# Neighbourhood attention: where GpSimd makes the eight pieces of the distance table

**Trace summary.** One profiled execution on the slowest core, in us unless ns is written; L12 is line 12 of the kernel. 1 busy time (PEld: TensorE's weight loads), 2 busy tenths in 40 slices (PEclk: granted clock), 3 DMA queues, 4 the chain that ended last, 5 costly groups with the idle time before them and its releaser, 6 DMA issues. The chain is left out here.

```text
span 3195.2 us, 49478 instructions
## 1 busy us (share of the span) xinstructions
PE 2960.6 (93%) x18187; PEld 2532.1 (79%) x18187; DVE 1602.6 (50%) x2954; ACT 1313.9 (41%) x1861; POOL 866.0 (27%) x825
## 2 busy tenths in 40 slices
PE   6999999599699999969997699999999999999698
PEld 5888888599477777757776499999999999999586
DVE  5111111387677777754444645555555555556244
ACT  4000000377577777762222334443434344444232
POOL 2321120432477777752212201100000010000100
PEclk9999999799899999989998899999999999999899
DMA  5322121554644444423334356666666666666342
GB/s 155 92 82 76 62 74 50 130 148 123 202 157 156 149 145 135 140 84 99 130 106 156 109 193 204 217 218 206 193 214 210 203 209 225 204 196 224 112 139 86
DMA packets 311642, 480.35 MB, mean 150 GB/s; under 512 B 50884, under 2 KB 239420, under 8 KB 302524
## 3 DMA queue, kind: packets, MB, share of 16 engines
q1 hardware_dynamic: 276944, 438.79, 42.1%
q0 software_dynamic: 9216, 33.56, 4.5%
q10 hardware_dynamic: 25324, 5.97, 0.9%
HBM read 385.41 MB, written 92.84 MB: 150 GB/s over the span
## 5 line engine op out<-in xcount | busy, mean ns | idle before, releaser
L2232 DVE TENSOR_TENSOR ex_w_lo<-gate_w_st,ex_w_hi 128x2048 fp32r<-128x2048 f32 x192 | 440.0, 2293 | 348.3 <-ACT ex_w_hi L2168 348.3
L2333 PE MATMUL ex_gu_ps<-ex_xt_hi,ex_w_hi 128*128 128x256 f32 x2048 | 574.3, 280 | 16.1 <-PE ex_y_ps L2354 11.3
L2334 PE MATMUL ex_gu_ps<-ex_xt_lo,ex_w_hi 128*128 128x256 f32 x2048 | 573.5, 280 | 0.0
L2335 PE MATMUL ex_gu_ps<-ex_xt_hi,ex_w_lo 128*128 128x256 f32 x2048 | 573.4, 280 | 0.0
L2168 ACT ACTIVATE ex_w_hi<-gate_w_st 128x2048 fp32r<-128x2048 f32 x192 | 367.4, 1915 | 319.2 <-PE ex_y_ps L2354 173.6
L2333 PEld LDWEIGHTS ex_gu_ps<-ex_xt_hi,ex_w_hi 128*128 128x128 f32 x2048 | 386.2, 189 | 22.9 <-issue 22.9
L2334 PEld LDWEIGHTS ex_gu_ps<-ex_xt_lo,ex_w_hi 128*128 128x128 f32 x2048 | 386.1, 189 | 0.0
L2335 PEld LDWEIGHTS ex_gu_ps<-ex_xt_hi,ex_w_lo 128*128 128x128 f32 x2048 | 386.1, 189 | 0.0
L429 PE MATMUL pr_out<-pr_h_hi,pr_w_all 128*128 128x512 f32 x1024 | 321.2, 393 | 14.1 <-DVE pr_h_lo L350 8.2
L1194 DVE CUSTOM_DVE_ANT_0 df_probs<-df_s_ps,df_bias,df_nmax 128x512 f32<-128x512 f32 x384 | 272.1, 747 | 96.4 <-issue 95.8
L2153 POOL DMA_INDIRECT h_res<-ex_y,ex_tokens_out x32 | 51.1, 1596 | 984.1 <-DVE ex_y L2265 937.0
(11 more groups left out here) (271 smaller groups left out, 5603.4 us busy)
## 6 DMA issues: line engine op xcount, KB each, us to landing
gate_w_st<-in_w_gate SPq DMA_DIRECT2D x64, 1024.0 KB, 5.2
gate_w_st<-in_w_up SPq DMA_DIRECT2D x64, 1024.0 KB, 5.4
gate_w_st<-in_w_down SPq DMA_DIRECT2D x64, 1024.0 KB, 4.9
df_bias<-alibi SPq DMA_DIRECT2D x63, 1024.0 KB, 5.2
feat_t<-pr_stage SPq DMA_DIRECT2D x64, 256.0 KB, 2.4
pr_wst<-in_w_in SPq DMA_DIRECT2D x12, 1024.0 KB, 6.3
pr_xt<-in_x SPq DMA_DIRECT2D x16, 512.0 KB, 4.1
v_tok<-pr_stage SPq DMA_DIRECT2D x32, 256.0 KB, 2.0
```

The lines of the kernel that those rows point to most:

```text
L2232: dve.tensor_tensor(w_lo[r][:, :], w_st[r][:, :], w_hi[r][:, :].bitcast(F32), ALU.subtract).then_inc(wlo_ready, 1)
L2333: pe.matmul(dst, hi[:, k, cols], xt_hi[:, k, :], start=(k == 0), stop=False)
L2334: pe.matmul(dst, hi[:, k, cols], xt_lo[:, k, :], start=False, stop=False)
L2335: mm = pe.matmul(dst, lo[:, k, cols], xt_hi[:, k, :], start=False, stop=(k == KB - 1))
```

**Starting point.**

| what | value |
|---|---|
| time, median of 3 | 3198.28 us |
| time of the profiled execution | 3197.15 us |
| its span | 3195.2 us |
| busy in the span: PE, DVE, ACT, POOL | 2960.6, 1602.6, 1313.9, 866.0 us |
| PE busy from 575 to 598 us | 3.93 us of 23.00 |
| PE busy from 626 to 637 us | 2.39 us of 11.00 |
| PE busy from 661 to 713 us | 50.41 us of 52.00 |

**Reference program.**

```python
def neighbourhood_attention(q, k, v, rpb):        # in reference(): 32 rows of 64 tokens, 8 heads of 64
    def row(r):
        rs = jnp.clip(r - kh // 2, 0, rows - kh)
        ...
        s = jnp.einsum('bnqhd,brnjhd->bhnqrj', q_r, k_b).astype(jnp.float32)
        s = jnp.where(mask, s + bias[None], -jnp.inf)
        pr = jax.nn.softmax(s, axis=(-2, -1))
        o = jnp.einsum('bhnqrj,brnjhd->bnqhd', pr.astype(v.dtype), v_b)

def differential_attention(q, k, v, lam, slopes):
    def block(args):
        s = jnp.einsum('bqhcd,bkhcd->bhcqk', q_i, k).astype(jnp.float32)
        dist = jnp.abs(qpos[:, None] - kpos[None, :])
        s = s - slopes[:, None, None, None] * dist
```

**Patch.** The eight iotas leave the loop over the units. They are now issued one after another, ahead of `inside_rows(0)` and `queries(0, 1)`, as soon as the small masks are ready. What each writes, the absolute values on ScalarE and the scalings on GpSimd stay as they were.

```diff
             pool.wait_ge(masked, 5)
             pool.wait_ge(own_ready, 3)
+            for i in range(PARTS):
+                pool.iota(dist[:, i * PART:(i + 1) * PART], pattern=[[-1, PART]], base=SEQ - P - i * PART,
+                          channel_multiplier=1, allow_small_or_imprecise_dtypes=True).then_inc(dist_made, 1)
             inside_rows(0)
             queries(0, 1)
...
                 i = n % UNITS
-                if h == 0 and i % 3 == 0 and i // 3 < PARTS:
-                    i = i // 3
-                    pool.iota(dist[:, i * PART:(i + 1) * PART], pattern=[[-1, PART]], base=SEQ - P - i * PART,
-                              channel_multiplier=1, allow_small_or_imprecise_dtypes=True).then_inc(dist_made, 1)
-                elif h == 0 and i % 3 == 2 and i // 3 < PARTS:
+                if h == 0 and i % 3 == 2 and i // 3 < PARTS:
                     alibi_part(0, i // 3)
                 elif h >= 1 and i < PARTS:
                     alibi_part(h, i)
```

**Outcome.** The kernel needs nearly the same time, 0.49% less.

The changed kernel took 3182.27 us (median of 5, 3181.13 to 3187.8) beside 3198.4 us before (3198.18 to 3201.72): a ratio of 0.9951, 95% interval 0.9936 to 0.9965, 16.1 us faster. Its profiled execution took 3181.13 us.

What follows compares the result with a forecast made beforehand. The prediction took one chain through ScalarE, exponentials and absolute values in one queue, to bound the stage. Gains of 4 and 10.4 us sum to 14.4 us, so 3198.3 becomes 3183.9; forecast 3184 us, 8 in 10 between 3179 and 3189.

Steps and rivals of the forecast that it cites:

- The iotas cost nothing: On GpSimd: eight iotas of 0.53 us, 4.3 us in all, fit into its 5.92 us idle before its first large operation.
- The way to end slower: Iotas delay inside table and splits by 4.3 us, the same units stop, TensorE's clock drops later: about 3203 us; slower, chance 0.01.
- The first wait is not won whole, because V lands late: At the first step, unit 0's product needs V and can start at about 596 us: 4 us gained, not 11.5.
- The second wait is won whole: At step 19, ScalarE's whole 10.40 us wait for the seventh iota, behind pair 1's splits and inside table, goes.
- two side effects: VectorE's low parts slowed beside GpSimd's splits, and a slow TensorE restart saved, were taken to cancel; no sizes given.
- The later pairs move up as they stand: After the two waits, the later pairs, and all behind the stage, move up unchanged.

**Why the prediction was right.**

**The main cause.** ScalarE runs one queue, in which the absolute values of the distance table stand between the exponentials of the units. Before the change it stood twice for an iota (the GpSimd operation that writes a piece of that table) that was behind long query splits on GpSimd: 11.50 us for the first piece and 10.40 us for the seventh. With all iotas made early both waits are gone, and the stage takes 207.2 us instead of 221.0 us. Each wait was shown by itself: with only the first six iotas early a wait of 10.3 us for the seventh piece stayed and the stage gained 3.1 us; with all eight made at once but behind the first splits, an 11.7 us wait for the first piece stayed and the stage gained 10.2 us.

**The time.** Forecast 3184 us (3179 to 3189), measured 3182.27 us. The sum was 4 us for the first wait and 10.4 us for the second, 14.4 us for the stage; it gained 13.8 us, 3.1 and 11.5 us less 0.8 us given back later. The other 2.3 us of the measured difference lie outside the stage, in code that did not change and whose time scattered over 7.7 us among six traces. Both waits were named and nearly all of the stage's gain comes from them; that the time is within 2 us of the forecast is luck in part, since one term was 0.9 us high, the other 1.1 us low, and the scatter outside the stage is larger than either.

**The iotas cost nothing: right.** Eight took 4.03 us (the forecast had 4.3 us from 0.53 us each, which makes 4.2), in an idle time of GpSimd of 5.92 us of which 1.60 us is left. The inside table (the masked bias table, GpSimd's first large operation) began 8.2 us into the stage instead of 8.4 us. The way to end slower, iotas that delay the table and the splits by 4.3 us and a lower clock for the denser work, did not come: the splits waited 2.98 us for their own load after the table, and the mean granted clock was 0.962 against 0.963 before, 1.00 in both from 1837 to 2940 us.

**The first wait is not won whole, because V lands late: right, its size a little high.** The forecast let the first product with V start at about 596 us and took 4 us from it; the product started at 597.56 us, and the stage gained 3.1 us up to unit 20. Of the 1.56 us between the two starts, 0.75 us is that the stage itself began later in that trace; the other 0.8 us is what the stage's gain lacks. The forecast took the end of traffic for the moment at which V can be used: in the changed kernel traffic ended between 595.75 and 597.00 us, and the product began 0.56 to 1.8 us after that. When the changed kernel ran again, V released the product another 0.9 us later into the stage, and the gain up to unit 20 was 2.4 us. The Trainium skill, "DMA: Bandwidth & Descriptors", "Anatomy of one DMA — SWDGE (gpsimd) path", puts most of a DMA's fixed cost of about 2 us into the receipt of the last write, ahead of the semaphore. The gap here does not contradict that, though these loads are issued by SyncE and the section is on another path; no run here shows in which part of the chain the gap arises. That V was the cap was shown by awaiting it block by block, with a semaphore for each column block: the stage then took 201.2 us, 6.0 us less.

**The second wait is won whole: right in kind, 1.1 us low in size.** The forecast took the 10.4 us that ScalarE waited and let two side effects cancel, low parts of the queries (the remainders that VectorE writes behind GpSimd's splits) slowed beside GpSimd and a slow restart of TensorE that is saved. A unit is a block of 64 queries; pair 0 has units 0 to 31, pair 1 units 32 to 63. The time between VectorE's bias operations of two units, in us, shows where the gain lies:

| units | before | after | gain |
|---|---|---|---|
| 20 to 22 | 14.45 | 4.05 | 10.40 |
| 22 to 25 | 4.41 | 3.87 | 0.54 |
| 25 to 27 | 3.33 | 4.55 | -1.22 |
| 27 to 30 | 7.04 | 5.26 | 1.78 |

The first line is the wait, with the slow restart in it. Before, TensorE stood 9.51 us and was then granted a clock of 0.50 from 638 to 640 us (the 1.2 GHz level), where the same score product took 0.64 us instead of 0.41. TensorE's timeline before:

```profile
637.90 0.90 PE L842 MATMUL na_t_ps<-na_ident,na_probs 128*128 128x128 f32 x3 [9.51 <-ACT na_probs L727]
...
639.74 0.64 PE L832 MATMUL na_s_ps<-na_k_hi,na_q_hi 128*128 128x352 f32 x1
```

and TensorE's timeline after, at a granted clock of 1.00:

```profile
626.82 0.41 PE L831 MATMUL na_s_ps<-na_k_hi,na_q_hi 128*128 128x352 f32 x1
```

How much of the 10.40 us is the restart is not separated by any run. The second line was not traced to a cause. The third is the slowing that the forecast let go: the inside table of pair 1 (632.31 to 634.34 us after) now runs beside VectorE's low parts and holds one pair of pieces for 1.88 us instead of 0.59 us.

The fourth line is the term that was left out, a collision that moved away. Before, GpSimd scaled the distance table for pair 1 from 649.68 to 655.76 us, just while VectorE wrote the low parts of pair 1's later queries. That scaling waits for the store of the table of pair 0, so its place does not follow the units: the units moved up by 13.8 us at unit 30, the scaling by 6.2 us. Timelines of GpSimd and VectorE before:

```profile
649.68 6.08 POOL L662 TENSOR_SCALAR na_dist<-na_dist 128x496 f32<-128x496 f32 x8 [6.35 <-DMA alibi<-na_dist]
...
649.83 1.73 DVE L762 SCALAR_TENSOR_TENSOR na_q_lo<-na_q_st,na_own,na_q_hi 128x384 fp32r<-128x384 f32 x2
...
652.16 1.71 DVE L762 SCALAR_TENSOR_TENSOR na_q_lo<-na_q_st,na_own,na_q_hi 128x384 fp32r<-128x384 f32 x2
...
654.46 1.71 DVE L762 SCALAR_TENSOR_TENSOR na_q_lo<-na_q_st,na_own,na_q_hi 128x384 fp32r<-128x384 f32 x2
```

and after, where the scaling comes behind them all (the last ends at 642.3 us):

```profile
637.76 1.12 DVE L761 SCALAR_TENSOR_TENSOR na_q_lo<-na_q_st,na_own,na_q_hi 128x384 fp32r<-128x384 f32 x2
...
643.44 4.60 POOL L662 TENSOR_SCALAR na_dist<-na_dist 128x496 f32<-128x496 f32 x8 [7.32 <-DMA alibi<-na_dist]
```

Three pairs of pieces at 0.6 us less each are 1.8 us, what the fourth line shows. Where only the first six iotas were early, the scaling still fell on these pieces and units 27 to 30 took 7.05 us as before; in the four traces without the second wait they took 5.26 us. No kernel moved the scaling alone.

**The later pairs move up as they stand: nearly.** Units 48 to 64, the second half of pair 1, took 0.8 us longer after than before, 26.8 against 25.9 us, but 26.0 us when the changed kernel was run again, so it is scatter between executions and not a steady cost of the change; what varies there was not traced.

**What to carry to other kernels.**

Where an engine with one ordered queue serves two purposes, look for the small side product whose producer stands behind something long: the wait it causes is charged to every main step behind it. Before counting such a wait as won, ask what else lands at the same time; here a load that released TensorE 3 us ahead of the old release took 8 of 11.5 us, and a finer semaphore on that load gave 6 us more. And judge a change of half a per cent by the time of the stage in which it acts, part by part: the part without loads in it repeated to 0.1 us and the part that hangs on them differed by 0.7 us between two traces of one kernel, while the unchanged rest of the kernel scattered over 7.7 us.

**What the runs showed of the hardware.**

A short VectorE operation can be held until a long GpSimd operation ends. In the kernel after, the eight first low parts of the queries on VectorE took 4.08 us together, before 2.39 us. The view of that tile from 578 to 590 us (count: minimum, median and maximum of one in ns):

```profile
L761 DVE SCALAR_TENSOR_TENSOR na_q_lo<-na_q_st,na_own,na_q_hi x8: 351/352/2031, 582.2 to 584.3; 128x128 fp32r<-128x128 f32 x8
```

Seven take 0.35 us, and one that starts at 584.3 us takes 2.03 us: it ends at 586.3 us, just behind GpSimd's inside table, which ran from 584.13 to 586.15 us. The changed kernel run again and its three variants, in which the table also ran beside these pieces, show the same (2.03 to 2.12 us for one of the eight). Before, the low parts were done at 583.62 us and that operation began at 583.60 us, and all eight took 0.35 us. No cost to the stage is seen: TensorE still stood 7.57 us for V behind it.

The iotas did no such thing. VectorE's low part of the keys took 0.69 us at 580.36 us, in the middle of the iotas, and 0.69 us before, when GpSimd was idle. The Trainium skill, "SBUF — State Buffer", "Who interferes with whom", says that VectorE and GpSimd share a pair of ports as an exclusive lock, and that a VectorE operation with two SBUF inputs needs it only against a GpSimd operation that reads SBUF. The trace agrees: the low parts have two SBUF inputs, the table operation reads SBUF and blocked one for 2.03 us, the iota reads nothing and left the keys' low part at 0.69 us.
